# Two output blocks by seven products of quarter blocks, with their sums placed where expert weights land later

### Which function is being tuned?

```python
D_MODEL, SEQ, N_EXPERTS, D_EXPERT = 2048, 256, 32, 512
y = jnp.concatenate([mlstm, moba, retention, nsa], axis=-1)   # 256 x 2048
x = x + gate1 * (y @ w_out[0])                                # 256 x 2048 times 2048 x 2048
h2 = modulate(rms(x, norm2_g), shift2, scale2)
x = x + gate2 * hier_moe(h2, router..., w1, w3, w2)           # 32 experts, 2048x512, 2048x512, 512x2048
```

### Which lines change?

Blocks wout 1 and wout 2 (`out1`, `out2`) become seven products of quarter blocks (1024 x 256 weights, 128 tokens), as in the chunks. The host stores their halves by quarters. Token sums of `YT` go into `Zpad[:, 4096:8192]`, the third weight sum into `consts` and `tmp`; the expert half that was loaded first into this part of `Zpad` is now the fifth, and waits for the sixth product of `out2`. `copy_corner`, `corners`, `sums_31` and `sums_24` serve the new blocks too.

```diff
+ALL_SEVEN = SEVEN + ('out1', 'out2')
+        y_sums = Zpad[:, 4096:8192].rearrange("p (s k t) -> p s k t", s=4, k=8)
...
+            z = tmp[:, 0:1024] if name[:3] == 'out' else zslot[name]
...
+            if name[:3] == 'out':
+                return consts[:, N_FIRST + 1024:N_EARLY], tmp[:, 1024:2048]
...
-                elif j == 2:
+                elif j == 1:
                     sp.wait_ge(sem["y_turned"], MIXED.index("r") + 1)
-                elif 3 <= j < 8:
-                    i = EXPERT_BASE - RING + j - 3
+                elif j == 4:
+                    sp.wait_ge(sem["products_done"], products_before('out2') + 5)
+                elif 2 <= j < 8:
+                    i = EXPERT_BASE - RING + j - (2 if j < 4 else 3)
...
-                for hf in range(2):
+                if n in (1, 2):
+                    seven_products(f'out{n}', 0)
+                    seven_products(f'out{n}', 1)
+                for hf in range(2 if n == 0 else 0):
...
+                if i == 0 and name[:3] == 'out':
+                    act.wait_ge(sem["x1_ready"], int(name[3:]))
...
+            square_sums(0, slice(0, 512))
+            for i in range(5):
+                copy_corner('out1', i)
+            keep_turned(0, 0, 4)
+            copy_corner('out2', 0)
+            square_sums(1, slice(512, 1024))
+            for i in range(1, 5):
+                copy_corner('out2', i)
+            keep_turned(1, 4, 8)
...
             def sums_31(name):
...
+                for i in halves_of(name):
                     dve.wait_ge(slot_full[i % RING], 16 * (i // RING + 1))
...
+                if name[:3] == 'out':
+                    for c in range(2):
+                        ins = tt_op(sum_3(name)[c], w12[:, 1024 * c:1024 * c + 1024], w22[:, 1024 * c:1024 * c + 1024],
+                                    ALU.add)
+                    ins.then_inc(sem["sums_ready"], 1)
...
+            dve.wait_ge(sem["yT_ready"], MIXED.index("r") + 1)
+            token_sums('out1')
+            sums_31('out1')
             for n in range(3):
-                item_done(dve, 'wout', n)
-                o = (n + 1) % 2 * 1024
-                residual(n, W[:, o:o + 1024], slice(512 * n, 512 * n + 512))
+                if n == 0:
+                    item_done(dve, 'wout', n)
+                    residual(n, W[:, 1024:2048], slice(0, 512))
+                else:
+                    corners(f'out{n}')
+                    residual(n, tmp[:, 0:1024], slice(512 * n, 512 * n + 512))
+                if n < 2:
+                    sums_24(f'out{n + 1}')
                 if n == 0:
                     dve.wait_ge(sem["shift_logits"], 1)
                     tt_op(rb[:], M[:, 1024:1060], rb[:], ALU.add).then_inc(sem["shift_read"], 1)
                 if n in ADA_BEHIND:
                     ada_accumulate(ADA_BEHIND[n])
+                if n == 0:
+                    sums_31('out2')
```

More of the change, by code:

```diff
@@ L294, in build_program, with token_side @@
         h_sums = buf_x[:].rearrange("p (s k t) -> p s k t", s=4, k=8)
-        S1, S4, S2, S3 = (h_sums[:, i] for i in range(4))
-        S4_later = slot_5.rearrange("p (k t) -> p k t", k=8)
-        h11, h12, h21, h22 = (hT[:, 8 * f:8 * f + 8, P * t:P * t + P] for t in range(2) for f in range(2))
+        y_sums = Zpad[:, 4096:8192].rearrange("p (s k t) -> p s k t", s=4, k=8)
+        def token_side(name):
+            of, sums = (YT, y_sums) if name[:3] == 'out' else (hT, h_sums)
+            quarters = [of[:, 8 * f:8 * f + 8, P * t:P * t + P] for t in range(2) for f in range(2)]
+            S1, S4, S2, S3 = (sums[:, i] for i in range(4))
+            if name in ('r_v', 'b_q', 'b_k'):
+                S4 = slot_5.rearrange("p (k t) -> p k t", k=8)
+            return *quarters, S1, S2, S3, S4
         turned_s = (ada_s[0], gat[:, 0:512])
@@ L369, in quarter_places, with halves_of @@
         def quarter_places(name):
-            z = zslot[name]
+            z = tmp[:, 0:1024] if name[:3] == 'out' else zslot[name]
             return [z[:, 256 * i:256 * i + 256] for i in range(4)]
+        def halves_of(name):
+            return [STREAM.index(('wout', int(name[3:]), hf) if name[:3] == 'out' else ('chunk', name, hf))
+                    for hf in range(2)]
         def quarters_of(name):
-            a, b = (ring[STREAM.index(('chunk', name, hf)) % RING] for hf in range(2))
+            a, b = (ring[i % RING] for i in halves_of(name))
             return a[:, 0:2048], a[:, 2048:4096], b[:, 0:2048], b[:, 2048:4096]
         def sum_3(name):
+            if name[:3] == 'out':
+                return consts[:, N_FIRST + 1024:N_EARLY], tmp[:, 1024:2048]
             return g1b[:] if name[0] == 'n' else pad[:, 0:2048]
         def sums_before(name):
-            return 1 + 4 * SEVEN.index(name)
+            return 1 + 4 * ALL_SEVEN.index(name) + int(name[:3] == 'out')
         def products_before(name):
-            return 5 * SEVEN.index(name)
+            return 5 * ALL_SEVEN.index(name)
         def corners_step(name):
@@ L397, in chunk_psum @@
         def chunk_psum(name):
+            if name[:3] == 'out':
+                o = (int(name[3:]) + 1) % 2 * 1024
+                return W[:, o:o + 1024]
             n = CHUNKS.index(name)
@@ L424, in build_program @@
         w12 = tmp[:, 1792:1808]
-        s36 = tmp[:, 1808:1844]
-        expert_ring = [(Zpad[:, 4096:8192], sem["more_full0"], 0), (Zpad[:, 8192:12288], sem["more_full1"], 0),
-                       (PPY[:], sem["more_full2"], 0)]
+        s36 = gat[:, 512:548]
+        expert_ring = [(Zpad[:, 8192:12288], sem["more_full1"], 0), (PPY[:], sem["more_full2"], 0)]
         expert_ring += [(ring[i % RING][:], slot_full[i % RING], FIRST_FILLS[i % RING])
                         for i in range(EXPERT_BASE - RING, EXPERT_BASE)]
+        expert_ring.insert(4, (Zpad[:, 4096:8192], sem["more_full0"], 0))
         expert_ring.append((Zpad[:, 0:4096], sem["more_full3"], 0))
@@ L679, in seven_products @@
             def seven_products(name, part):
-                s, n = SEVEN.index(name), CHUNKS.index(name)
+                s = ALL_SEVEN.index(name)
                 w11, w12, w21, w22 = quarters_of(name)
@@ L687, in product @@
                     for k in range(8):
-                        ins = pe.matmul(to, left[:, k, :], right[:, 256 * k:256 * k + 256], start=(fresh and k == 0),
-                                        stop=(k == 7), skip_group_check=True)
+                        r = right[k // 4][:, 256 * (k % 4):256 * (k % 4) + 256] if isinstance(right, tuple) else \
+                            right[:, 256 * k:256 * k + 256]
+                        ins = pe.matmul(to, left[:, k, :], r, start=(fresh and k == 0), stop=(k == 7),
+                                        skip_group_check=True)
                     return ins
+                h11, h12, h21, h22, S1, S2, S3, S4 = token_side(name)
                 first = FIRST_PRODUCTS.get(name, 2)
@@ L694, in seven_products @@
                     if i == 0:
-                        pe.wait_ge(sem["chunk_copied"], {3: 1, 4: 2}.get(n, n - 1))
+                        if name in SEVEN:
+                            n = CHUNKS.index(name)
+                            pe.wait_ge(sem["chunk_copied"], {3: 1, 4: 2}.get(n, n - 1))
                         half_arrives()
@@ L716, in seven_products @@
                         pe.wait_ge(sem["corner_copied"], 5 * s + 3)
-                        product(r2, S4_later if name in ('r_v', 'b_q', 'b_k') else S4, w22, False).then_inc(
-                            sem["products_done"], 1)
+                        product(r2, S4, w22, False).then_inc(sem["products_done"], 1)
                     else:
@@ L1190, in copy_corner @@
             def copy_corner(name, i):
-                s, dst = SEVEN.index(name), chunk_psum(name)
+                s, dst = ALL_SEVEN.index(name), chunk_psum(name)
                 z11, z12, z21, z22 = quarter_places(name)
@@ L1198, in copy_corner @@
                 else:
-                    act.wait_ge(half_used, halves_used(STREAM.index(('chunk', name, int(i == 4))) + 1)[0])
-                if i == 3 and s > 0:
+                    act.wait_ge(half_used, halves_used(halves_of(name)[int(i == 4)] + 1)[0])
+                if i == 0 and name[:3] == 'out':
+                    act.wait_ge(sem["x1_ready"], int(name[3:]))
+                if i == 3 and s > 0 and name != 'out2':
                     act.wait_ge(sem["chunk_copied"], chunk_no(SEVEN[s - 1]))
@@ L1340, in keep_turned @@
                 act.activation(Z[:, k0 * T:k1 * T], M[:, o:o + (k1 - k0) * T], ACT.Copy).then_inc(sem["xT_copied2"], 1)
-            for n in range(3):
-                square_sums(n, slice(512 * n, 512 * n + 512))
-                keep_turned(n, 4 * n, 4 * n + 4)
+            square_sums(0, slice(0, 512))
[7 more added lines that the diff above has]
+            keep_turned(1, 4, 8)
+            square_sums(2, slice(1024, 1536))
+            keep_turned(2, 8, 12)
```

(36 more changed lines are left out.)

### What does the profiler show before the change?

One profiled execution on the slowest core, in us unless ns is written; L12 is line 12 of the kernel. 1 busy time (PEld: TensorE's weight loads), 2 busy tenths in 40 slices (PEclk: granted clock), 3 DMA queues, 4 the chain that ended last, 5 costly groups with the idle time before them and its releaser, 6 DMA issues.

```text
span 1638.3 us, 18178 instructions
## 1 busy us (share of the span) xinstructions
PE 1379.0 (84%) x7533; PEld 783.3 (48%) x7533; DVE 625.7 (38%) x948; ACT 191.3 (12%) x472; POOL 30.5 (2%) x35
## 2 busy tenths in 40 slices
PE   5999999999999999998787677678767678777767
PEld 4668888678888754663333123123223223223223
DVE  4557783799863555232221121120121121112203
ACT  2002212211112010130100100100101001001001
POOL 0000100000000000010000000000000000000000
PEclk9999999999999999999888788788788778878879
DMA  9997787677856678869999999999999999999997
GB/s 395 428 427 293 294 334 301 255 286 283 336 230 257 256 275 353 359 272 424 428 428 428 428 428 429 428 428 429 429 429 428 428 429 428 429 428 428 428 428 314
DMA packets 44538, 611.92 MB, mean 374 GB/s; under 512 B 4896, under 2 KB 5168, under 8 KB 6736
## 3 DMA queue, kind: packets, MB, share of 16 engines
q1 hardware_dynamic: 42848, 604.00, 88.7%
q0 software_dynamic: 1072, 6.44, 0.9%
q10 hardware_dynamic: 576, 0.89, 0.1%
HBM read 609.21 MB, written 2.10 MB: 373 GB/s over the span
## 4 chain that ended last, share of the span: by engine, by line
DMA 51%; PE 44%; DVE 4%; issue 0%; SPq 0%; ACT 0%; DVEq 0%
DMA ring<-in_exp_w 34%; PE W L688 12%; DMA Zpad<-in_exp_w 9%; PE W L667 7%; DMA ring<-in_stream 5%; PE W L1027 5%; PE M L1119 5%; DMA tail<-in_exp_w 3%; DVE tail L1472 2%; PE W L1003 2%; PE W L675 2%; PE A L1137 2%; PE W L1071 1%; PE M L651 1%; PE W L1084 1%; PE W L641 1%
## 5 line engine op out<-in xcount | busy, mean ns | idle before, releaser
L1472 DVE SCALAR_TENSOR_TENSOR tail<-ring,small,tail 128x512 f32<-128x512 f32 x300 | 225.6, 752 | 10.5
L1119 PE MATMUL M<-ring,g1b 128*32 128x512 f32 x1024 | 148.9, 714 | 64.0 <-DMA ring<-in_exp_w 63.9
L1405 DVE TENSOR_TENSOR consts<-A,tail 32x512 f32<-32x512 f32 x128 | 87.9, 686 | 157.5 <-PE A L1137 154.4
L1983 DVE SCALAR_TENSOR_TENSOR tail<-tail,M 128x128 f32<-128x128 f32 x32 | 9.2, 288 | 297.3 <-ACT tail L1382 297.3
L1091 PEld LDWEIGHTS M<-consts,tail 128*128 128x128 f32 x512 | 69.5, 211 | 94.8 <-ACT tail L1384 61.5
L1137 PE MATMUL A<-Zpad,tail 128*32 128x512 f32 x512 | 86.5, 811 | 31.3 <-DMA Zpad<-in_exp_w 25.8
L667 PE MATMUL W<-buf_h,ring 128*128 128x256 f32 x512 | 111.9, 379 | 0.0
L667 PEld LDWEIGHTS W<-buf_h,ring 128*128 128x128 f32 x512 | 96.7, 190 | 12.9
L1119 PEld LDWEIGHTS M<-ring,g1b 128*32 128x32 f32 x1024 | 30.8, 120 | 147.6 <-DMA ring<-in_exp_w 91.4
L688 PE MATMUL W<-ring,buf_h 128*128 128x256 f32 x432 | 96.7, 380 | 0.0
L1119 PE MATMUL M<-Zpad,g1b 128*32 128x512 f32 x512 | 72.1, 688 | 29.0 <-DMA Zpad<-in_exp_w 29.0
(11 more groups left out here) (317 smaller groups left out, 1339.9 us busy)
## 6 DMA issues: line engine op xcount, KB each, us to landing
ring<-in_stream SPq DMA_DIRECT2D x88, 2048.0 KB, 12.1
ring<-in_exp_w SPq DMA_DIRECT2D x88, 2048.0 KB, 38.4
Zpad<-in_exp_w SPq DMA_DIRECT2D x64, 2048.0 KB, 32.0
PPY<-in_exp_w SPq DMA_DIRECT2D x24, 2048.0 KB, 30.9
tail<-in_exp_w SPq DMA_DIRECT2D x16, 2048.0 KB, 45.2
Zpad<-in_early SPq DMA_DIRECT2D x8, 1536.0 KB, 10.6
buf_x<-in_x SPq DMA_DIRECT2D x2, 1024.0 KB, 6.9
buf_h<-in_x POOLq DMA_DIRECT2D x1, 2048.0 KB, 12.1
```

Of the source, the lines that this page charges most:

```text
L1119: ins = pe.matmul(M[32 * j:32 * j + 32, 512 * w13:512 * w13 + 512], XT[:, kk, 32 * q:32 * q + 32], w[:, 512 * k:512 * k + 512], start=(kk ...
L1405: return dve.tensor_tensor(o, x, y, op)
L1472: ins = dve.scalar_tensor_tensor(acc, w, cs[:, kk:kk + 1], acc, ALU.mult, ALU.add)
```

### How long did it take before?

| | |
|---|---|
| time, median of 3 runs | 1641.67 us (1641.35 to 1650.01) |
| profiled execution: its time, its span | 1640.05 us, 1638.3 us |
| TensorE busy, VectorE busy, ScalarE busy | 84%, 38%, 12% |
| chain of waits, by engine | DMA 51%, TensorE 44%, VectorE 4% |
| granted clock, 600 to 680 us | 1.00 |
| DMA, 600 to 640, 640 to 680, 680 to 720 us | 293, 356, 244 GB/s |
| DMA, 720 to 760, 800 to 840, 840 to 880 us | 424, 429, 428 GB/s |
| matmuls of wout 3 end | 708.9 us |
| first expert matmul starts | 726.8 us |

### What was predicted before the run?

The prediction took TensorE to set the end. With the 6.7 us saving and the waits for halves and sums, out2 ends 12 us later, moving the end from 1641.7 to 1654 us, range 1647 to 1662.

### Did it help?

The kernel now needs 1.2% more time.

| | before | after |
|---|---|---|
| time, median | 1641.51 us (1641.00 to 1650.01, 4 runs) | 1665.13 us (1661.99 to 1670.08, 4 runs) |
| ratio | | 1.0121, 95% interval 1.0089 to 1.0154 |
| profiled execution: time, span | 1640.05, 1638.3 us | 1670.08, 1668.3 us |
| first product of wout 0 to the end of wout 3 | 117.3 us | 135.7 us |

The change makes the kernel slower by 1.2%, which is 20 us of 1641.5; the ratio is not the quotient of the two medians, which is 1.0144. The profiled execution after is the longest of its four, and the spans differ by 30 us.

What follows compares the result with a forecast made beforehand.

Steps and rivals of the forecast that it cites:

- The arithmetic saves 6.7 us: Blocks wout 1 and 2: seven quarter products take 24.2 us against 27.5 for a plain block; two blocks save 6.7 us.
- TensorE sets the end, and behind wout 3 the rest moves along: Whole kernel: TensorE runs blocks without a gap; what shifts wout 3's end shifts the kernel's end, by 12 us.
- Block 1: 6 us lost to the late second half, an end 3 us late: wout 1: second half lands near 625, third product's sum ready at 634 against 628; end near 651.5 against 648.5.
- Block 2: third product near 672 us, end near 689.5, 12 us late: wout 2: ada 22 ends at 649, halves land at 657 and 661; third product near 672, end 689.5 against 677.
- Expert halves still fit before the end of wout 3: Stream ahead of wout 3's end: the six expert halves, pushed back by ada 23, still fit before it.
- The sum: Whole kernel: the end moves by the same 12 us as out2's end, from 1641.7 to 1654 us.
- the loss of the two blocks: wout 1 and wout 2: waits for late halves and VectorE's sums make out2 end 12 us later, 689.5 against 677.

### Why was the prediction right in direction and too small in size?

**The main cause, as measured.** Seven products need sums of both halves of a block, made by VectorE. These sums were put ahead of an adaLN item (ada 22, weights that VectorE sums) whose two ring slots are due for the second half of ada 23 and the first half of the next output block, in a stream that loads in order. VectorE waited 6.1 us for the second half of output block 1, and ada 22, behind this wait and the sums, ran 15.5 us later. The halves of block 2 came later with it: the second landed 73.1 us behind the first product of block 0, against 57.5 in a kernel with block 2 alone by seven products. There VectorE waited about as long for it (12.8 us, against 13.0), but TensorE was still in the plain block 1 and then waited only 1.8 us. In the changed kernel TensorE waited 17.7 us in the two blocks. With only the order of the stream changed (block 1 ahead of ada 22, block 2 ahead of ada 23) and every instruction kept, the stretch from the first product of output block 0 to the end of block 3 fell from 135.7 to 115.5 us (117.3 before the change), and the ratio of times from 1.0121 to 0.9977. The same order in the kernel without seven products changed nothing (ratio 1.0007). So neither the products nor the sums are what costs, nor is the order by itself, but that the two meet.

**The arithmetic saves 6.7 us.** Right (6.6 by the rows of after): quarter products started 3.45 us apart, and with block 2 alone by seven products it took 26.3 us, of which 1.8 is a wait, instead of 27.5.

**TensorE sets the end, and behind wout 3 the rest moves along.** Right: the first expert product came 20.0 us later in the stretch counted from wout 0, of which 18.4 were the blocks. The other 1.6 us were the 32 products just ahead of the experts, 9.04 us instead of 7.41, at a granted clock of 0.84 from 743 to 754 us. They took 9.04 us with block 2 alone by seven products too, where the blocks were no slower than before, so this part does not come from the late blocks. Another 1.2 us were added between there and the end, which no run explains.

**Block 1: 6 us lost to the late second half, an end 3 us late.** The mechanism was right, the size too small. The second half landed 35.8 us behind wout 0, against the 33.7 forecast (625 us in the old trace): the estimate, 5 us behind a first half that itself took the median of 7.8, was 2.1 us short, of which 0.8 is that 613 + 7.8 + 5 makes 625.8 and not 625. And it left out the clock. TensorE's granted clock was 0.70 in the 5 us of idle time and 0.62 right behind it, partly at the lower of its two levels (1.2 and 2.4 GHz), and the two products that followed took 8.7 us instead of 6.9. The block ended 7.0 us late, not 3. The clock's 1.8 us of this did not reach the end, as the next block waited for ada 22 and not for this one.

**Block 2: third product near 672 us, end near 689.5, 12 us late.** Counted alike, the third product started at 674.9 and the block ended at 695.2. Of the 5.7 us that are missing, 2.9 are the later start: ada 22 began 2.4 us later than forecast, and the second half landed 4.9 us behind the first, where 4 was reckoned. The rest, but for rounding, is again the clock: 0.50 to 0.52 around the long wait, and 10.0 us for two products instead of 6.9. With TensorE kept busy by spare products in its idle times, the clock stayed at 1.00, the pairs took 6.9 to 7.0 us, and the stretch was 3.3 us shorter. The Trainium skill, "TensorE: Matmul & The Clock Gate", section "Part 1: The HAM clock gate (the "warmup" mystery)", says that the default state is throttled and activity releases the throttle; by that rule the trace agrees, with 0.50 in the idle stretch and 1.00 with the spare products.

**Expert halves still fit before the end of wout 3.** Right: the queue moved 19 GB/s from 728 to 734 us, so it had nothing left to load that it was allowed to, and the first expert products started without a wait. That the fifth expert half waits for the sixth product of block 2 showed no cost: the kernel with the other order of the stream keeps this wait and was not slower than before.

**The sum.** Forecast was 12 us and 1654 us; the ratio makes 20 us and 1661.4 us of the 1641.5, just under the stated upper end of 1662. The medians as run, 1665.13 against 1641.51, lie 23.6 us apart, and the first is above that end. A part of this may be the slow form of an earlier passage, worth some 6 us (last section): the profiled execution after had it and the one before had not; for the other executions no trace shows it. The step that was mis-sized is the loss of the two blocks, 12 us forecast and 18.4 measured. A term for the clock behind a wait was missing: 3.1 us of it, in block 2, reached the end, and keeping TensorE busy won back 3.3. The landing of the second halves was put too early, which gave 2.9 us. That 1661.4 still lies inside the range is owed to its width and not to the sum.

### What carries over to other kernels?

When an engine gets a new job on data from a ring that is filled in order, follow the slots: ask which later loads wait for the work that the job pushes back, and put the data of the job ahead of data that the same engine takes after it. A trick that needs a whole block at once, where the plain form takes it half by half, needs its loads earlier by more than the sums take. And price an idle time of several microseconds on TensorE above its length, since the products behind it can be slow as well; here two waits of 5.7 and 6.6 us brought 1.8 and 3.1 us on top.

### What did the runs show of the hardware that was not expected?

What a short wait of TensorE costs does not follow from its length alone. In the changed kernel, after 2.5 us of waiting for the second half of block 1, the next product took its usual 3.7 us. With ada 22 put ahead of the sums, the same product took 5.4 us after a wait of 2.2. After 1.8 us, with block 2 alone by seven products, a pair took 7.0 us; after 2.4 us, with the other order of the stream, it took 8.7.

Times of the kernel before spread more widely than its first runs told (1640.31 to 1657.40 us over 14 runs on one chip). A possible source shows in the profiles: around 460 us, where TensorE waits for a half, for sums and does many products one column wide, its clock comes back soon or late. The window from 460 to 480 us of the kernel before (columns as above):

```profile
460.00:480.00 20.00, 20.00 (x109) 17.52 (x108) 9.33 (x12) 5.43 (x26) 1.87 (x2) 0.93 0.62 266
```

and of the changed kernel, whose code is the same there:

```profile
460.00:480.00 20.00, 17.86 (x68) 15.85 (x69) 4.03 (x11) 0.13 (x1) 0.00 (x0) 0.57 0.70 300
```

In three of the eight profiled executions the clock was 0.91 to 0.93 from 460 to 480 us, and two sums of adaLN partials on TensorE that stand on either side of this passage started 32.9 to 33.0 us apart; in the other five it was 0.57 to 0.60 and they were 38.9 to 39.6 us apart. This is some 6 us that a single execution has or lacks, in code that none of the kernels changed, nearly a third of the effect under study. It is why parts of this study rest on a stretch counted from its own start. What decides between the two forms was not tried, and that they make the whole spread is not shown.
